# A 4-row bias table, alternating row halves, a first weight chunk in two halves, and both column halves per token block

**Trace summary.** One profiled execution on the slowest core, in us unless ns is written; L12 is line 12 of the kernel. 1 busy time (PEld: TensorE's weight loads), 2 busy tenths in 40 slices (PEclk: granted clock), 3 DMA queues, 4 the chain that ended last, 5 costly groups with the idle time before them and its releaser, 6 DMA issues.

```text
span 1371.0 us, 22833 instructions
## 1 busy us (share of the span) xinstructions
PE 1334.5 (97%) x9190; PEld 1201.5 (88%) x9190; DVE 1067.8 (78%) x1395; ACT 666.4 (49%) x907; POOL 61.2 (4%) x90
## 2 busy tenths in 40 slices
PE   6999999998999999999999999999999999999997
PEld 6999899997999999998898689888889978988886
DVE  6887698677887889768877887687887568768786
ACT  3534464444433375444312855566651276556663
POOL 1020100003000000000200400000000000000000
PEclk9999999999999999999999999999999999999999
DMA  8544644554454543543764043798865514478792
GB/s 270 154 154 155 225 163 157 187 176 138 126 183 148 190 154 124 185 164 124 235 188 141 8 150 118 257 304 277 298 224 185 185 32 153 134 257 304 264 313 79
DMA packets 195064, 249.66 MB, mean 182 GB/s; under 512 B 5850, under 2 KB 168922, under 8 KB 194960
## 3 DMA queue, kind: packets, MB, share of 16 engines
q1 hardware_dynamic: 189200, 227.66, 50.6%
q0 software_dynamic: 5072, 18.73, 3.8%
q10 hardware_dynamic: 688, 1.82, 0.3%
HBM read 246.09 MB, written 2.10 MB: 181 GB/s over the span
## 4 chain that ended last, share of the span: by engine, by line
PE 82%; DVE 13%; ACT 1%; issue 1%; DMA 1%; POOL 1%; SPq 0%; DVEq 0%; ACTq 0%; POOLq 0%
PE bank L531 39%; PE bank L1179 8%; PE bank L563 7%; PE bank L1238 5%; PE bank L1216 4%; PE bank L790 4%; DVE wL L2116 3%; PE bank L617 2%; DVE proj L2294 1%; PE bank L665 1%; DVE wH L2114 1%; PE bank L1084 1%; PE bank L686 1%; PE bank L1260 1%; DMA ring<-in_w_in 1%
## 5 line engine op out<-in xcount | busy, mean ns | idle before, releaser
L531 PE MATMUL bank<-hH,wH 128*128 128x256 f32 x1624 | 466.8, 287 | 4.0 <-DVE wL L2116 3.8
L531 PE MATMUL bank<-hL,wH 128*128 128x256 f32 x1624 | 460.3, 283 | 0.0
L531 PE MATMUL bank<-hH,wL 128*128 128x256 f32 x1488 | 421.7, 283 | 0.0
L2116 DVE TENSOR_TENSOR wL<-ring,wH 128x2048 fp32r<-128x2048 f32 x156 | 356.9, 2291 | 40.8 <-ACT wH L1940 23.1
L531 PEld LDWEIGHTS bank<-hH,wH 128*128 128x128 f32 x1624 | 312.3, 192 | 12.1 <-DVE wL L2116 5.9
L531 PEld LDWEIGHTS bank<-hL,wH 128*128 128x128 f32 x1624 | 312.4, 192 | 0.8 <-issue 0.2
L531 PEld LDWEIGHTS bank<-hH,wL 128*128 128x128 f32 x1488 | 286.3, 192 | 0.0
L1940 ACT ACTIVATE wH<-ring 128x2048 fp32r<-128x2048 f32 x53 | 101.8, 1921 | 15.1 <-PE bank L563 10.1
L1624 ACT ACTIVATE big<-bank 128x512 f32<-128x512 f32 x40 | 23.9, 598 | 112.4 <-PE bank L531 112.3
L1667 ACT ACTIVATE wH<-ring 128x2048 fp32r<-128x2048 f32 x36 | 68.7, 1908 | 0.1
L2294 DVE SCALAR_TENSOR_TENSOR proj<-convs,PC,proj 128x256 f32<-128x256 f32 x120 | 58.1, 484 | 4.0
(11 more groups left out here) (518 smaller groups left out, 2571.7 us busy)
## 6 DMA issues: line engine op xcount, KB each, us to landing
ring<-in_w_gate SPq DMA_DIRECT2D x40, 1024.0 KB, 5.1
ring<-in_w_in SPq DMA_DIRECT2D x34, 1024.0 KB, 5.5
ring<-in_moe_w_down SPq DMA_DIRECT2D x29, 1024.0 KB, 6.3
ring<-in_moe_w_gate SPq DMA_DIRECT2D x27, 512.0 KB, 4.8
ring<-in_moe_w_up SPq DMA_DIRECT2D x27, 512.0 KB, 5.8
ring<-in_sb_w_in SPq DMA_DIRECT2D x9, 1024.0 KB, 5.1
ring<-in_w_out SPq DMA_DIRECT2D x8, 1024.0 KB, 5.1
ring<-in_ab_w_in SPq DMA_DIRECT2D x8, 1024.0 KB, 5.9
```

The source lines that it names most:

```text
L531: last = mm(ps[:, m * CW:m * CW + (width if token_major else S)], a, b, start=k == 0 and i == 0, stop=k == KT - 1 and i == 2)
L2116: tt(low, raw_w, high, ALU.subtract).then_inc(split_ready, 1)
```

**Starting point.**

| what | value |
|---|---|
| median of 3 runs | 1369.62 us (1369.6 to 1370.35) |
| the profiled execution: its span | 1371.0 us |
| PE busy | 1334.5 us (97%) |
| PEld busy | 1201.5 us (88%) |
| DVE busy | 1067.8 us (78%) |
| ACT busy | 666.4 us (49%) |
| chain that ended last: PE, DVE | 82%, 13% |
| whole kernel: PE idle before L625 until DMA | 6.5 us |
| whole kernel: PE idle before L507 until DVE wL | 3.7 us, once |
| L1535, ACT writes one k-block of `hH` | 471 ns median, 8 times at each layer start |
| L507, PE, one product, 24 in all | 274 to 579 ns |

**Reference program.**

```python
# layer l of the first block: h is 256 tokens x 1024
h = rmsnorm(x, norm_pre[l])
(hq, hf_f, hf_b, hi, ...) = split_cols(h @ w_in[l])

# position bias of the window attention, one row of 4 heads for each distance
def banded_position_bias(rel_bias):
    qi = jnp.arange(AT_BLOCK)[:, None]
    sj = jnp.arange(3 * AT_BLOCK)[None, :]
    rel = (sj - AT_BLOCK) - qi
    return jnp.transpose(rel_bias[t5_bucket(rel)], (2, 0, 1)).astype(F32)

# compressed scores of the second block, 8 heads of 64, 15 compressed keys
s_c = jnp.einsum('bqkgd,bnkd->bkgqn', qb, kc) * scale
```

**Patch.** There are four edits. The bias table becomes one product with 4 output rows, made early in layer 0 (after the transposes of `memT`), copied out as 4 rows, stored, spread to 128 rows by a DMA from memory to memory, and read back along diagonals as before. The compressed scores open both banks and alternate rows 0 to 63 and 64 to 127. The first weight chunk is loaded by two DMAs and split in two halves. `highs_first` does both column halves for each k-block.

```diff
@@ highs_first
-            def highs_first(dst, w_h, w_l, lows):
+            def highs_first(ps, w_h, w_l, lows, halved):
                 for k in range(KT):
+                    if halved and k in (0, KT // 2):
+                        eng.wait_ge(*((half_split, 1) if k == 0 else (split_ready, 1)))
                     if k % 2 == 0:
                         eng.wait_ge(high_ready, nth(pe, high_ready))
-                    mm(dst, w_h(k), hH[:, k, :], start=k == 0, stop=False)
-                    mm(dst, w_l(k), hH[:, k, :], start=False, stop=False)
+                    for m in range(2):
+                        dst, cols = ps[:, m * CW:m * CW + S], slice(m * P, (m + 1) * P)
+                        mm(dst, w_h[:, k, cols], hH[:, k, :], start=k == 0 and m == 0, stop=False, skip_group_check=True)
+                        mm(dst, w_l[:, k, cols], hH[:, k, :], start=False, stop=False, skip_group_check=True)
                 for k in range(KT):
                     if k % 2 == 0:
                         eng.wait_ge(*lows[k // 2])
-                    last = mm(dst, w_h(k), hL[:, k, :], start=False, stop=k == KT - 1)
+                    for m in range(2):
+                        last = mm(ps[:, m * CW:m * CW + S], w_h[:, k, m * P:(m + 1) * P], hL[:, k, :], start=False,
+                                  stop=k == KT - 1, skip_group_check=True)
@@ tensor, layer 0
                     transposes("memT", XM)
+                    eng.wait_ge(rel_loaded, 32)
+                    eng.wait_ge(consts_made, nth(pe, consts_made))
+                    ps = open_bank(eng, "rel")
+                    mm(ps[0:AT_HEADS, :], relrow[0:REL_BUCKETS + 1, :], reltab, start=True, stop=True).then_inc(*fills("rel"))
...
-                if l == 0:
-                    eng.wait_ge(rel_loaded, 32)
-                    eng.wait_ge(consts_made, nth(pe, consts_made))
-                    for h in range(AT_HEADS):
-                        ps = open_bank(eng, ("rel", h))
-                        mm(ps[:, :], relrow[0:REL_BUCKETS + 1, h:h + 1].to_broadcast([REL_BUCKETS + 1, P]), reltab,
-                           start=True, stop=True).then_inc(*fills(("rel", h)))
@@ compressed_scores
-                for par in range(2):
-                    ps = open_bank(eng, ("cl", par))
-                    r0 = par * HD
-                    for g in range(NSA_H // 2):
-                        for t in range(T):
...
+                both = [open_bank(eng, ("cl", par)) for par in range(2)]
+                for g in range(NSA_H // 2):
+                    for t in range(T):
+                        c = (2 * g + t) * 16
+                        kv = g // 2
+                        for par in range(2):
+                            r0 = par * HD
@@ sync
+                    if i == 0:
+                        sp.dma_start(dst[:, 0:KT // 2, :], src[:, 0:KT // 2, :]).then_inc(half_landed, 16)
+                        dst, src = dst[:, KT // 2:, :], src[:, KT // 2:, :]
                     sp.dma_start(dst, src).then_inc(landed[raw_slot[i]], 16)
@@ gpsimd
-            eng.dma_start(rel_d.ap().rearrange("h p n -> p h n"), relwide).then_inc(rel_stored, 16)
+            eng.dma_start(rel_rows.ap(), relrows).then_inc(rel_stored, 16)
             eng.wait_ge(rel_stored, 16)
+            eng.dma_start(rel_d.ap(), rel_rows.ap().unsqueeze(1).to_broadcast([AT_HEADS, P, 512])).then_inc(rel_spread, 16)
+            eng.wait_ge(rel_spread, 16)
@@ vector
+            def split_half(part):
+                cols = slice(part * KT * CW // 2, (part + 1) * KT * CW // 2)
+                raw_w, high, low = raw_tile(0)[:, cols], high_tile(0)[:, cols], low_tile(0)[:, cols]
+                eng.wait_ge(*((half_landed, 16) if part == 0 else landed_at(0)))
+                v.tensor_copy(high, raw_w).then_inc(ve_done, 1)
+                eng.wait_ge(ve_done, own(ve_done))
+                tt(low, raw_w, high, ALU.subtract).then_inc(*((half_split, 1) if part == 0 else (split_ready, 1)))
...
             normalise(X, XN, rstd, rstd_ready, (half_normed, normed))
+            split_half(0)
...
-            split_for(None, 1)
+            split_half(1)
             low_parts(("hT", 0), "npre", 0)
```

More of the change, by code:

```diff
@@ L152, in build @@
         reltab = big[0:REL_BUCKETS + 1, 0:2 * S]
-        relwide = big[:, 2048:4096].rearrange("p (h n) -> p h n", h=AT_HEADS)
+        relrows = big[0:AT_HEADS, 2048:2560]
         ones_row = ones[:, 0:1].to_broadcast([P, S])
@@ L258, in build @@
         branch_loaded = [sem(f"branch{i}_loaded") for i in range(2)]
+        rel_spread = sem("rel_spread")
+        half_landed, half_split = map(sem, ("half_landed", "half_split"))
         ve_done, se_done, pool_done = map(sem, ("ve_done", "se_done", "pool_done"))
@@ L366, in next_split @@
             high_user[slot] = last_item
-            pe.wait_ge(split_ready, n + 1)
+            if n:
+                pe.wait_ge(split_ready, n + 1)
             return high_tile(n), low_tile(splits[n])
@@ L387, in build @@
         rel_d = nc.dram_tensor("rel_spread", (AT_HEADS, P, 512), F32, kind="Internal")
+        rel_rows = nc.dram_tensor("rel_rows", (AT_HEADS, 512), F32, kind="Internal")
         block = ctx.enter_context(nc.Block())
@@ L511, in highs_first @@
                         eng.wait_ge(*lows[k // 2])
-                    last = mm(dst, w_h(k), hL[:, k, :], start=False, stop=k == KT - 1)
+                    for m in range(2):
+                        last = mm(ps[:, m * CW:m * CW + S], w_h[:, k, m * P:(m + 1) * P], hL[:, k, :], start=False,
+                                  stop=k == KT - 1, skip_group_check=True)
                 return last
             def columns(key, parts, token_major=False, width=CW, arrivals=None, spare=(False, False), scalar=False, mid=None):
+                halved = not splits
                 w_h, w_l = (a.rearrange("p (k n) -> p k n", k=KT) for a in next_split(eng, parts, key, width, spare, scalar))
@@ L520, in columns @@
                 if arrivals:
-                    highs_first(ps[:, 0:S], lambda k: w_h[:, k, 0:P], lambda k: w_l[:, k, 0:P], arrivals)
-                for m in range(1 if arrivals else 0, 2):
+                    last = highs_first(ps, w_h, w_l, arrivals, halved)
+                for m in range(0 if arrivals else 2):
                     for k in range(KT):
@@ L899, in compressed_scores @@
                 eng.wait_ge(roped, 3)
-                for par in range(2):
-                    ps = open_bank(eng, ("cl", par))
-                    r0 = par * HD
-                    for g in range(NSA_H // 2):
-                        for t in range(T):
-                            c = (2 * g + t) * 16
-                            kv = g // 2
-                            last = mm(ps[:, c:c + NC_], QA[r0:r0 + HD, g * S + t * P:g * S + (t + 1) * P],
+                both = [open_bank(eng, ("cl", par)) for par in range(2)]
[5 more added lines that the diff above has]
+                            r0 = par * HD
+                            last = mm(both[par][:, c:c + NC_], QA[r0:r0 + HD, g * S + t * P:g * S + (t + 1) * P],
                                       kcc[r0:r0 + HD, kv * NC_:(kv + 1) * NC_], start=True, stop=True)
-                    last.then_inc(*fills(("cl", par)))
+                            if (g, t) == (NSA_H // 2 - 1, T - 1):
+                                last.then_inc(*fills(("cl", par)))
             def inside_values():
@@ L1428, in _ @@
             scale_memory(0)
-            for h in range(AT_HEADS):
-                eng.wait_ge(*emptied_at(("rel", h)))
-            eng.dma_start(rel_d.ap().rearrange("h p n -> p h n"), relwide).then_inc(rel_stored, 16)
+            eng.wait_ge(*emptied_at("rel"))
+            eng.dma_start(rel_rows.ap(), relrows).then_inc(rel_stored, 16)
             eng.wait_ge(rel_stored, 16)
+            eng.dma_start(rel_d.ap(), rel_rows.ap().unsqueeze(1).to_broadcast([AT_HEADS, P, 512])).then_inc(rel_spread, 16)
+            eng.wait_ge(rel_spread, 16)
             for t in range(T):
@@ L1643, in _ @@
                                 copy_out(("memT", j), memT[:, 2 * j:2 * j + 2, :].rearrange("p k s -> p (k s)"))
+                            copy_out("rel", relrows, part=AT_HEADS)
                         for key in FILL[i - 1]:
@@ L1656, in _ @@
                 if l == 0:
-                    for h in range(AT_HEADS):
-                        copy_out(("rel", h), relwide[:, h, :])
                     eng.wait_ge(sink_loaded, 16)
@@ L2147, in _ @@
             done_splits = [0]
+            def split_half(part):
[5 more added lines that the diff above has]
+                tt(low, raw_w, high, ALU.subtract).then_inc(*((half_split, 1) if part == 0 else (split_ready, 1)))
+                done_splits[0] = part
             def normalise(src, dst, r, ready, halves_):
```

**Effect.** The kernel needs nearly the same time, 0.2% less.

The changed kernel takes 1368.51 us (median of 20 runs, 1366.24 to 1370.02), the kernel before 1370.12 us (median of 20 runs, 1368.19 to 1373.26). The ratio is 0.998 (95% interval 0.9974 to 0.9987), so about 2.7 us or 0.2% less (1370.12 x 0.002; between 1.8 and 3.6 us). The medians themselves lie 1.6 us apart; gains in what follows are taken from the ratios where nothing else is said. The forecast was 11.5 us less.

What follows compares the result with a forecast made beforehand. TensorE was taken as the bound (97% busy), with VectorE's weight splits close behind. Start 1.8, column halves 0.8, bias table 5.4 and compressed scores 3.5 sum to 11.5 us less: 1358.1 us, range 1353.5 to 1364.5 us.

Steps and rivals of the forecast that it cites:

- the bias table: Layer 0: eight passes become two, 2.6 us, and a low clock behind them goes, 3.3 us; 5.9 us together, 5.4 counted.
- off the path: Layer 0: the table's stores and reads go earlier, where they were taken to cost nothing.
- The product itself: Table products in layer 0: eight passes of about 0.45 us each become two, 2.6 us less.
- The clock drop behind the table: After the table's products: clock 0.50 for 4 us and 0.78 for 6 us, 3.3 us lost, expected to go.
- The compressed scores: Thin products, 3.87 us: alternating halves save 1.5 us, and 2.0 of 3.4 us from the clock (chance 0.6); 3.5 us counted.
- The start: First chunk split in halves: TensorE starts 3.2 us earlier, but VectorE's chain moves up only 1.5 to 2 us; 1.8 counted.
- Both column halves per block: Fills the 0.9 us of TensorE's waits for ScalarE at L507, partly hidden by the next splits; 0.8 us counted.

**Why the prediction was wrong.**

The forecast was 1358.1 us, faster by 11.5 us; measured was about 2.7 us (ratio 0.998). The sign was right and the size was four times too large. The step that failed is the bias table: 5.4 of the 11.5 us were counted for it, and it gave none.

**The main cause: the spread of the bias table was taken to be off the path, and it stalled the weights.** The forecast said that the table's stores and reads go earlier, off the path, and put their cost at nothing without a reason. In fact the spread from 4 rows to 128, a DMA of 1 MB from memory to memory, has the 4 heads as its outermost dimension. It ran at 102 GB/s with a DMA share of 0.26 of 16 engines and took 16 us to land, at 79 to 94 us. A weight chunk asked for at 79.5 us landed after 15.3 us, just behind the spread, where it took 5.1 us before. The next one, asked for at 86.6 us, landed after 11.2 us, with the bias read and the gain's load coming behind the spread; in the kernel before, the chunks at this place landed in 5.4 us. VectorE idled 5.3 us, TensorE 3.4 us, and then TensorE ran 4 us at a clock of 0.60. Shown by three runs: with the 128 rows outermost the kernel took 1363.5 us (ratio to before 0.9949), with the slow spread held until 147 us 1364.1 us (0.9953), and with the old table put back 1366.1 us (median of six runs, a seventh of 3308.9 us left out; 0.9969), all below the 1368.5 us (0.998) of the changed kernel. The intervals of the first two end at 0.9966 and 0.9968, below the 0.9974 at which that of the changed kernel begins; that of the third, to 0.9982, overlaps it. So the table's edit, forecast as 5.4 us gained, did not gain; by the ratios it cost 1.5 us (1370 x (0.998 - 0.9969)), with an uncertainty of about 2 us. Laying its spread out or placing it otherwise gave 3.7 to 4.2 us (1370 x (0.998 - 0.9953) and 1370 x (0.998 - 0.9949)).

The layout is the larger part of it (TensorE's wait went from 3.4 to 1.5 us, and the drop to 0.60 behind it went) and not the whole. With 128 rows outermost the chunk asked for at 86.8 us still took 9.2 us, beside the bias read and the gain's load, and those 1.5 us of wait were left. With the slow spread held back, a chunk asked for in its midst took 10.2 us. It was still under way when the spread was the only other traffic and 0.26 of the DMA engines' time was in use, so the slow layout by itself does hold a chunk back. There nothing waited for that chunk.

The Trainium skill, in "DMA: Bandwidth & Descriptors", section "Rules for kernel authors", says that an outermost dimension smaller than 16 confines a whole DMA to at most that many engines, and advises to put the 128 partitions outermost. The trace agrees: share 0.26, 4 of 16, with 4 outermost, and share 1.01 at 336 GB/s with 128 outermost. The section "Issuing engines are not separate DMA queues" of the same page of the Trainium skill says that DMAs of all issuing engines share the same engines; here the spread was GpSimd's and the late chunk SyncE's.

**The product itself was priced right.** Four products after the last level became one early: 2.6 us were forecast. With the spread held back, the first use of the bias in the trace came 1.4 us earlier than with the old table (177.6 against 179.0 us), though that execution had lost 1.3 us in its first 48 us (VectorE's first work on `memT` at 46.9 against 45.6 us): 2.7 us. The times agree, within about 3 us: 2.7 us lie between the old table (0.9969) and the early product with its spread laid out by rows (0.9949).

**The clock drop behind the table was read from one execution.** The forecast counted 2.8 of 3.3 us for a clock of 0.50 at 150 to 154 us. In a second execution of the kernel before, and in three kernels with the same old table, the clock there was 1.00. It was a property of the profiled execution. The hint stood in the profile of the kernel before: a span of 1371.0 us beside a median time of 1369.6 us, though a run's time is some 1.7 us longer than its span (1366.24 against 1364.5 us).

**The compressed scores came out nearly as forecast.** 3.5 us were counted. The 32 records went from 3.87 us (3.81 and 3.32 us in two other executions) to 1.96 us, 1.4 to 1.9 us where 1.5 were forecast, and alone the edit gave 2.9 us (1.5 to 4.2). The low clock behind them was found in all three profiled executions with one half after the other (over 736 to 748 us 0.72, 0.72 and 0.86) and in none of the five with alternating halves (1.00). That it was worth 2.0 us on average is plausible and not shown, since drops in untouched stretches come and go between executions (0.83 over 700 to 710 us in two of the five, 1.00 in the rest). The Trainium skill, in "TensorE: Matmul & The Clock Gate", section "What's actually happening", calls the number of slow products at a kernel's start run-variable; the trace agrees: from 14.3 us on the products stood 0.21 us apart, and not 0.12 us, until about 20.0 and 18.2 us in two executions of the kernel before and until about 19.1 us in the kernel with the scores alone, whose start is the same.

**The start: the right mechanism, a size that the times do not bear out.** The forecast was that TensorE starts 3.2 us earlier and VectorE's splits leave 1.8 us of it. TensorE did start 3.2 us earlier (11.04 us), ended the first projection at 17.6 us, and then waited 2.49 us for the second split, which ended at 20.04 us where it had ended at 20.8 us. VectorE reached its work on `memT` at 45.4 us and not at 47.0 to 47.9 us, so the trace has 1.6 to 2.5 us there. Alone, the start's edits and the block order gave a ratio of 0.9999 (0.9987 to 1.0011), at most 1.8 us; on top of the alternating scores they gave 1.4 us, with an uncertainty of about 2 us.

**Both column halves per block gave nothing.** 0.8 us was counted. In layer 1 the first projection ended earlier, and TensorE then waited 0.70 us for the split of the next one, which was copied out 13.9 us after ScalarE's first write of `hH`, as before. In the second block TensorE gained 0.1 us. The wait moved from ScalarE's blocks to VectorE's split.

Together, by the ratios: the scores alone 2.9 us (0.9979); with start and blocks added 1.4 us more (0.9969); with the table added 1.5 us lost (0.998). That leaves 2.7 us, where 3.5 + 1.8 + 0.8 + 5.4 were forecast. The first step has an uncertainty of 1.4 us, each of the two others, as the difference of two ratios, of about 2 us.

**What to carry to other kernels.**

A DMA that nothing seems to wait for still uses the engines on which the next weight chunk is due. Look at the outermost dimension of its pattern, and at what is asked for while it runs; here 1 MB laid out by 4 heads cost about 4 us, the same megabyte laid out by 128 rows cost little, and so did the slow one sent where the chunk that it held back was not needed yet.

A clock drop seen in one profile is to be looked up in a second one of the same kernel before its removal is counted as a gain. And an earlier start of one engine is worth only what the engine that feeds it moves up too.

**What had not been expected of the hardware.**

The granted clock differs between executions of the same program in whole stretches, without any difference in the work. The kernel before had 0.50 at 150 to 154 us in one execution and 1.00 in the other. Five of its 20 runs lie at 1372.7 us and above and fifteen at 1368.2 to 1372.1 us. One such drop is about as large as that distance: 0.50 over 150 to 154 us and 0.78 over 154 to 160 us come to 2.0 + 1.3 us. That it makes the longer runs is not shown, but of 32 further runs of this kernel seven took over 1372.6 us, and four of these had a mean clock of 0.989 or 0.990, as the execution with the drop (0.990); none of the 25 others was below 0.993.

In these traces slow products cost time only where TensorE was what the next step waited for. In the kernel before it was, at the start: with its products 0.21 us apart until about 18.2, 19.1 and 20.0 us in three executions with this start, VectorE's work on `memT` began at 47.0, 47.5 and 47.9 us, half of the added slow time later. In the kernel with the start's edits alone they were slow until 12.2 us, TensorE waited 2.5 us for the second split all the same, and the work began at 45.4 us. The clock of a window did not always show this: over 13 to 20 us it was 0.76, 1.00 and 0.52 in the three executions, so the one until 19.1 us is missing in it. The step from one product to the next showed it each time.

The thin 64-row products ran in half the time once neighbours used different row halves: 32 records in 1.96 us and not 3.32 to 3.87 us.
